# Retention scores of all heads from tokens times (Wk' q), with the attention items among the own units

**Profiler page.** The page is one execution under the profiler, slowest core; times in us unless marked ns, Lnnn a source line. Parts: engine busy times, 40 slices in busy tenths (PEclk is TensorE's granted clock), DMA queues, the critical chain, the costliest instruction groups (busy, mean ns, idle before and its releaser), DMA issues.

```text
span 460.0 us, 8247 instructions; the slowest of 8 cores (453.4 to 460.0 us)
## 1 busy us (share of the span) xinstructions
PE 437.5 (95%) x3466; PEld 419.5 (91%) x3466; DVE 166.4 (36%) x447; ACT 103.0 (22%) x213; POOL 18.2 (4%) x27
## 2 busy tenths in 40 slices
PE   7996999998999999987999999899999999999994
PEld 4986998996899999977999999889999999999994
DVE  3479620226324423655010126645232222221112
ACT  4567030024132222521221022200220010020000
POOL 0000104003000000000000202000000000000000
PEclk8997999999899999998999999999999999999998
DMA  8872119599110128299980599767979899885001
GB/s 234 297 250 71 61 37 307 171 293 231 44 46 28 47 70 262 90 285 327 343 277 1 158 291 371 243 220 252 301 258 293 300 280 297 264 272 183 1 0 48
DMA packets 25428, 89.76 MB, mean 195 GB/s; under 512 B 3100, under 2 KB 3392, under 8 KB 25264
## 3 DMA queue, kind: packets, MB, share of 16 engines
q1 hardware_dynamic: 23728, 84.45, 56.6%
q0 software_dynamic: 1376, 4.49, 3.7%
q10 hardware_dynamic: 288, 0.30, 0.2%
HBM read 87.27 MB, written 1.95 MB: 194 GB/s over the span
## 4 chain that ended last, share of the span: by engine, by line
PE 83%; DMA 6%; DVE 6%; ACT 3%; issue 2%; SPq 1%; DVEq 0%; ACTq 0%
PE own_ps L562 48%; PE big_ps L582 8%; PE big_ps L827 7%; PE own_ps L582 4%; DMA x_raw<-in_x_all 4%; DMA tok_raw<-in_x_tok 2%; PE big_ps L624 2%; PE big_ps L625 2%; PE big_ps L626 2%; PE task_ps L714 2%; PE task_ps L701 1%; PE own_ps L866 1%; DVE tok_lo L1158 1%; PE task_ps L802 1%; DVE gn_rstd L1380 1%
## 5 line engine op out<-in xcount | busy, mean ns | idle before, releaser
L562 PE MATMUL own_ps<-own,w_raw 128*128 128x130 f32 (+1 forms) x416 | 55.9, 292 | 0.8 <-DVE gate_g L1173 0.5
L562 PEld LDWEIGHTS own_ps<-own,w_raw 128*128 128x128 f32 x416 | 52.4, 190 | 3.9 <-issue 2.0
L582 PE MATMUL big_ps<-xt,w_hi 128*128 128x342 f32 x192 | 49.8, 342 | 2.0 <-ACT xt L907 2.0
L582 PEld LDWEIGHTS big_ps<-xt,w_hi 128*128 128x128 f32 x192 | 33.1, 195 | 4.4 <-ACT xt L907 2.5
L1179 DVE TENSOR_TENSOR gate_up<-own_ps,rstd 128x130 f32<-128x130 f32 x44 | 12.9, 293 | 56.5 <-PE own_ps L562 56.4
L582 PE MATMUL own_ps<-xt,w_hi 128*128 128x342 f32 x96 | 31.6, 330 | 0.0
L562 PE MATMUL own_ps<-hn,w_raw 128*128 128x130 f32 x256 | 29.0, 274 | 0.0
L562 PEld LDWEIGHTS own_ps<-hn,w_raw 128*128 128x128 f32 x256 | 28.8, 190 | 0.0
L582 PE MATMUL big_ps<-xt,w_lo 128*128 128x342 f32 x96 | 23.8, 330 | 0.0
L624 PE MATMUL big_ps<-w_hi,xt 128*128 128x256 f32 x64 | 19.3, 302 | 4.3 <-ACT k L922 4.3
L1092 ACT ACTIVATE gate_up<-gate_up 128x130 f32<-128x130 f32 x22 | 6.9, 312 | 67.6 <-DVE gate_up L1179 67.6
(11 more groups left out here) (251 smaller groups left out, 789.5 us busy)
## 6 DMA issues: line engine op xcount, KB each, us to landing
w_raw<-in_w_all SPq DMA_DIRECT2D x62, 512.0 KB, 7.1
w_freed<-in_w_all SPq DMA_DIRECT2D x22, 512.0 KB, 5.6
w_tokens<-in_w_all SPq DMA_DIRECT2D x19, 512.0 KB, 5.5
w_late<-in_w_all SPq DMA_DIRECT2D x19, 512.0 KB, 5.3
x_raw<-in_x_all SPq DMA_DIRECT2D x8, 513.0 KB, 12.1
w_raw<-in_w_qk SPq DMA_DIRECT2D x8, 512.0 KB, 5.4
tok_raw<-in_x_tok SPq DMA_DIRECT2D x8, 512.0 KB, 8.7
w_once<-in_w_all SPq DMA_DIRECT2D x4, 512.0 KB, 13.5
```

Source lines behind the costliest of these rows:

```text
L562: mm = pe.matmul(ps[:, 0:m.shape[1]], w[:, k, :], m, start=first and k == 0, stop=last and k == nk - 1)
L582: mm = pe.matmul(dst[:, 0:PART], w[:, k, :], x[:, k, PART * part:PART * part + PART], start=start, stop=stop)
```

**Timings so far.**

| what | before |
|---|---|
| time, median of 3 (lowest to highest) | 462.6 us (460.63 to 484.48) |
| the profiled execution's own time | 461.82 us |
| its span on the slowest core (all cores) | 460.0 us (453.4 to 460.0) |
| busy: TensorE matmul, weight load | 437.5 us, 419.5 us |
| busy: VectorE, ScalarE, GpSimd | 166.4, 103.0, 18.2 us |
| DMA | 89.76 MB, mean 195 GB/s |
| instructions | 8,247 |

**Task.**

```python
hn = _rms_norm(x, norm_mix)                    # 1024 tokens x 1024
rq, rk, rv, rg, aq, ak, av, gr, ga = split(hn @ w_in)
scores = einsum('nihd,njhd->nhij', rq, rk) * decay
ro = einsum('nhij,njhv->nihv', scores, rv) + cross
s1 = s0 * gamma ** c + einsum('njhd,njhv->nhdv', rk * tail, rv)
o_g = softmax(aq_g @ ak_g.T * 64 ** -0.5 - slopes * dist) @ av_g   # dilated windows
merged = sigmoid(gr) * (norm(ro) * silu(rg)) @ w_ret + sigmoid(ga) * merge(o_g) @ w_att
x = x + merged @ w_out                         # then SwiGLU, residual, final norm
```

**Patch.** The keys of all tokens are no longer computed. For each head, u = Wk' q is formed from the transposed key weights (1024 x 128 per panel) and the core's 128 queries, all four heads interleaved per query, beside 64 columns of the key weights themselves for the state rows. u is split into a high and a low part, and each of eight token tiles is multiplied by it in three passes (token_scores), ahead of each of the first gates. VectorE multiplies a score tile by a table that holds decay and tail of all heads; the split into `mix_hi` and `mix_lo` is one instruction each for a tile. The sample's key product comes from VectorE (sample_key). The attention items go to the ends of panels 14 to 27, one step each. Panels 20 to 33 use three buffers, since the others hold u; later ones use nine more. The tokens are converted during the second set of gates. ScalarE empties the first keys before the squares of the tokens.

```diff
-N_RQ, N_RK, N_RG, N_GR, N_RV, N_GA = 18, 22, 26, 34, 42, 50
+N_RQ, N_RG, N_GR, N_RV, N_GA = 18, 26, 34, 42, 50
+RQ, UQ = (18, 19, 21, 23), (20, 22, 24, 25)
-TOK_AFTER = [N_RG + 6] * TOK_RING + [N_RG + 8 + kt for kt in range(TILES - TOK_RING)]
+LOW, KEPT, FREED, ONCE, TOKENS, LATE = range(4, 6), range(3), range(3, 12), range(12, 16), range(16, 20), range(20, 25)
+FIRST_LOW, FIRST_KEPT = N_V1, UQ[0]
+FIRST_ONCE, FIRST_FREED, FIRST_TOKENS, FIRST_LATE = N_GR, N_GR + 7, N_RV + 12, N_RV + 16
+TOK_AFTER = [N_RG + 2] * TOK_RING + [N_GR + 7] * (TILES - TOK_RING)
-STEP_AT = [((19, LAST), None), ((20, LAST), (21, LAST))]
-STEP_AT += [((N_RK + h, 2 * x), (N_RK + h, 2 * x + 1)) for h in range(HEADS - 1) for x in range(4)]
+STEP_AT = [((N_Q2 + s, LAST), (N_Q2 + s, LAST)) for s in range(ITEMS + 2)]
...
 # panel_done
+            elif n in UQ:
+                eng.wait_ge(big_done, B_QU + UQ.index(n) + 1)
+                eng.wait_ge(u_split, UQ.index(n) + 1)
+                eng.wait_ge(k_dotted, UQ.index(n) + 1)
...
 # TensorE
-            def full_unit(n, b):
-                parts = all_parts(n, b)
+            def keys_on_queries(h):
+                w = whole(UQ[h])
+                own_read(pe, UNIT[RQ[h]])
+                ps = big_slot(B_QU + h)
+                for d in range(KT):
+                    mm = pe.matmul(ps[:, d // 4, P * (d % 4):P * (d % 4) + P], w[:, d, :], q_ret[:, h, 0:P], start=True, stop=True)
+                mm.then_inc(big_done, 1)
+            def token_scores(kt):
+                if kt == 0:
+                    pe.wait_ge(u_split, HEADS + 1)
+                ps = big_slot(B_SC + kt)
+                first, half = MIX_N[0] - MIX_N[kt], MIX_N[0] // 2
+                parts = [(ps[:, 0, 0:MIX_N[kt]], first, MIX_N[0])] if kt else [(ps[:, 0, 0:half], 0, half), (ps[:, 1, 0:half], half, 2 * half)]
+                t = slice(P * kt, P * kt + P)
                 for k in range(KT):
-                    all_products(n, k, parts, (big_done, own_done))
-                    if k < KT - 1:
-                        tasks(n, k)
+                    for x, u in ((xt_hi, u_hi), (xt_hi, u_lo), (xt_lo, u_hi)):
+                        for dst, lo, up in parts:
+                            mm = pe.matmul(dst, x[:, k, t], u[:, k, lo:up], start=k == 0 and x is xt_hi and u is u_hi,
+                                           stop=k == KT - 1 and x is xt_lo)
+                mm.then_inc(big_done, 1)
...
+                if N_RG <= n < N_RG + TILES:
+                    token_scores(n - N_RG)
-                elif N_RK <= n < N_RG:
-                    full_unit(n, B_RK + n - N_RK)
+                elif n in UQ:
+                    keys_on_queries(UQ.index(n))
...
 # ScalarE
-            for k in range(3):
-                x_square(k)
-            act.wait_ge(rstd_ready, 1)
             tokens_out(N_K0, B_K0, k0[:, 0, :], s0_kv[:, 0, :])
             tokens_out(N_K0 + 1, B_K0 + 1, k0[:, 1, :], s0_kv[:, 1, :])
-            for k in range(3, KT):
+            for k in range(KT):
                 x_square(k)
...
+                if n in UQ:
+                    h = UQ.index(n)
+                    ps = big_full(act, B_QU + h)
+                    if h == 0:
+                        act.wait_ge(slice_loaded, 16)
+                        act.activation(u_hi[:, :, HEADS * P:MIX_N[0]], w_slice[:], ACT.Copy).then_inc(u_high, 1)
+                    act.activation(u_heads(u_hi, h), ps.rearrange("p a (b q) -> p (a b) q", q=P), ACT.Copy).then_inc(u_high, 1)
+                if N_RG <= n < N_RG + TILES:
+                    kt = n - N_RG
+                    big_read(act, B_SC + kt)
+                    act.activation(mix_block(mix_hi, kt), mix_f[:, kt % 2, 0:MIX_N[kt]], ACT.Copy).then_inc(mix_high, 1)
+                if N_GR <= n < N_GR + TILES:
+                    kt = n - N_GR
+                    act.wait_ge(big_done, B_SC + TILES)
                     act.wait_ge(tok_loaded[kt % TOK_RING], 16 * (kt // TOK_RING + 1))
                     act.activation(tok_hi[:, kt, :], tok_raw[:, kt % TOK_RING, :], ACT.Copy).then_inc(tok_high, 1)
...
 # VectorE
+            def mix_weights(kt):
...
+                dve.scalar_tensor_tensor(out=dst, in0=src, scalar=key_col2[:, kt:kt + 1], in1=table, op0=ALU.mult, op1=ALU.mult)\
+                   .then_inc(big_free[(B_SC + kt) % 2], 1)
+            def mix_low(kt):
+                dve.wait_ge(mix_high, kt + 1)
+                subtract(mix_block(mix_lo, kt), mix_f[:, kt % 2, 0:MIX_N[kt]], mix_block(mix_hi, kt)).then_inc(mix_split, 1)
+            def u_low(h):
...
+                dve.wait_ge(u_high, h + 2)
+                ps = big_ps[:, (B_QU + h) % 2].rearrange("p a (b q) -> p (a b) q", q=P)
+                subtract(u_heads(u_lo, h), ps, u_heads(u_hi, h)).then_inc(big_free[(B_QU + h) % 2], 1)
+                big_read(dve, B_QU + h)
+                dve.sem_inc(u_split, 1)
+            def sample_key(h):
...
+                dve.wait_ge(w_loaded[SLOT[UQ[h]]], 16 * USE[UQ[h]])
+                dve.scalar_tensor_tensor(out=dot_out[:], in0=flat(raw_of(UQ[h])), scalar=1.0, in1=x_row[:],
+                                         op0=ALU.mult, op1=ALU.mult, accum_out=k_dot[:, h:h + 1]).then_inc(k_dotted, 1)
...
+                if N_RG <= n < N_RG + TILES:
+                    mix_weights(n - N_RG)
+                    mix_low(n - N_RG)
+                elif n in UQ:
+                    u_low(UQ.index(n))
+                    sample_key(UQ.index(n))
```

More of the change, by code:

```diff
@@ L89 @@
 RING, HI = 8, 4
[L90 to L95, removed]
+SPLITS = [N_K0, N_K0 + 1, N_V0, N_V0 + 1]
+LOW, KEPT, FREED, ONCE, TOKENS, LATE = range(4, 6), range(3), range(3, 12), range(12, 16), range(16, 20), range(20, 25)
+FIRST_LOW, FIRST_KEPT = N_V1, UQ[0]
+FIRST_ONCE, FIRST_FREED, FIRST_TOKENS, FIRST_LATE = N_GR, N_GR + 7, N_RV + 12, N_RV + 16
 N_SLOTS = LATE[-1] + 1
@@ L106, in ring_plan @@
                 queue = list(more) + queue
+        if n == FIRST_KEPT:
+            queue = [i for i in queue if i in KEPT]
         i = queue.pop(0)
@@ L118 @@
 SLOT, BEFORE, USE = ring_plan()
-assert [SLOT[n] for n in SPLITS[:4]] == [0, 1, 2, 3] and max(SLOT[n] for n in SPLITS) < RING
-TOK_AFTER = [N_RG + 6] * TOK_RING + [N_RG + 8 + kt for kt in range(TILES - TOK_RING)]
-SPLIT_AT = {N_RK + h: N_RQ + 1 + h for h in range(HEADS)}
-U_RET, U_ATT, U_OUT, U_GU, U_DOWN = 58, 66, 70, 78, 122
-B_K0, B_V0, B_RK, B_U = 0, 2, 4, 8
+assert [SLOT[n] for n in SPLITS] == [0, 1, 2, 3] and all(SLOT[n] in KEPT for n in range(FIRST_KEPT, N_GR))
+TOK_AFTER = [N_RG + 2] * TOK_RING + [N_GR + 7] * (TILES - TOK_RING)
+UNIT = {}
+for _n in range(N_ATT):
+    if _n not in UQ:
+        UNIT[_n] = len(UNIT)
+U_RET, U_ATT, U_OUT, U_GU, U_DOWN = 54, 62, 66, 74, 118
+B_K0, B_V0, B_QU, B_SC, B_U = 0, 2, 4, 8, 16
 MERGED_AT, VAR_AT, SCORE_AT, SPREAD_AT = 34, (48, 52), 56, 60
@@ L152 @@
         PLACED.setdefault(_second, []).append(f"turn{_s - 1}")
[L153 to L156, removed]
 TASK = {}
@@ L169 @@
 N_CONST = 0
-for _name, _w in (("ident", P), ("ones", P), ("mean", P), ("mean_d", P), ("slopes", ITEMS), ("gamma", 2 * HEADS), ("tail", HEADS * TILES),
+for _name, _w in (("ident", P), ("ones", P), ("mean", P), ("mean_d", P), ("slopes", ITEMS), ("gamma", 2 * HEADS),
                   ("eps", 2)):
@@ L205, in tables @@
         small[:, at:at + n] = part[name]
-    decay = np.zeros((HEADS, P, Q_ALL), f)
+    mix = np.zeros((P, MIX_ALL), f)
     for kt in range(TILES):
         diff = t_own[None, PER_TILE * kt:] - t_key[kt][:, None]
+        pairs = np.zeros((P, Q_N[kt], HEADS))
         for h in range(HEADS):
-            decay[h, :, Q_AT[kt]:Q_AT[kt] + Q_N[kt]] = np.where(
-                diff >= 0, np.exp(np.maximum(diff, 0) * log_gamma[h]) * DK ** -0.5, 0)
+            pairs[:, :, h] = np.where(diff >= 0, np.exp(np.maximum(diff, 0) * log_gamma[h]) * DK ** -0.5, 0)
+        last = np.exp((SEQ - 1 - t_key[kt][:, None]) * log_gamma[None, :]).repeat(SLICE, axis=1)
+        mix[:, MIX_AT[kt]:MIX_AT[kt] + HEADS * Q_N[kt]] = pairs.reshape(P, -1)
+        mix[:, MIX_AT[kt] + HEADS * Q_N[kt]:MIX_AT[kt] + MIX_N[kt]] = last
     dist = np.full((P, sum(KEYS_W)), FAR, f)
@@ L227, in tables @@
     sample = (-8.0 * slopes.reshape(GROUPS, AH)[group].T * far[None]).astype(f).reshape(1, -1)
-    return {"c_small": small, "c_decay": decay, "c_dist": dist, "c_sample": np.ascontiguousarray(sample)}
+    return {"c_small": small, "c_mix": mix, "c_dist": dist, "c_sample": np.ascontiguousarray(sample)}
 class Steps:
@@ L334, in build @@
         mix_lo = at(R3 + 11264, "mix_lo", [MIX_ALL], F32R)
[L335 to L338, removed]
+        mix_f = at(R3 + 22528, "mix_f", [2, MIX_N[0]])
+        mix_table = at(R3 + 11264, "mix_table", [MIX_ALL])
+        dot_out = at(R3, "dot_out", [D])
+        gain_row = at(R3 + 4096, "gain_row", [D])
         w_late = at(R3 + 9312, "w_late", [len(LATE), KT, P])
@@ L353, in build @@
         gate_g = at(R4 + 9280, "gate_g", [KT, T])
```

(159 more changed lines are left out.)

79 lines of the change are left out of this document (30 added, 49 removed).

**Predicted.** TensorE was taken to bound the kernel where the change acts. 18 us less work plus 3 at the start, less 15 and 3 of waits, gave about 4 us and a little for the gates: 458 us, range 446 to 468.

**Effect.** The edit saved 0.94% of the run time.

The kernel after the change takes 0.9906 of the time before (interval 0.9889 to 0.9924): about 4.4 us of 461.8 us. The profiled execution took 457.27 us, its span is 455.5 us on the slowest core, 449.9 to 455.5 over the cores. Times and spans compared here leave out the executions, and the cores, in which a die's clock was disturbed; there are some for every kernel here. One correction to the description of the change: the attention items stand at panels 12 to 25 (`N_Q2` is 12), not 14 to 27.

What follows compares the result with a forecast made beforehand.

Steps and rivals of the forecast that it cites:

- Less TensorE work: Key panels give way to score tiles and Wk'q panels: about 60 us removed, 34.6 and 7 added, net 18 us less.
- The start: At the start, emptying the first keys ahead of the squares returns some 3 of TensorE's 4.3 us wait.
- The waits at the four panels that form u: At each Wk'q panel, copies and sample key delay the attention outputs: 3.6 us, four times, 14 to 15 us lost.
- The waits of the other attention steps: At the other attention steps, TensorE waits about 3 us in all for softmax and transposed probabilities.
- The idle time among the gates: Tokens' second half is loaded and split within eight gates instead of sixteen, so most of 5.1 us idle stays.
- The strongest other way: VectorE's queues are longer hidden, overlapping the next unit; nearly all 21 us kept, 442 us; faster by over 2%, chance 0.3.
- The way to a slower kernel: Panel loads, three buffers deep, stall each step by 2 us more: 475 us; slower by over 2%, chance 0.1.

**Why the prediction was right, and where its steps missed.**

The forecast was 458 us, range 446 to 468, a small gain within 2%; measured is 0.9906 (0.9889 to 0.9924) of 461.8 us, about 457.5. The main cause of so small a gain lies between the first own unit (an own unit is a panel's eight matmuls on the core's own columns) and the mixing of the tokens: 16.7 us of TensorE work fell away there, but TensorE is idle for 11.4 us more, because it waits for VectorE at the panels that form u = Wk' q, and it loses 6.5 us more to the half clock that follows these waits. The waits were forecast, the half clock was not. With VectorE's order turned round at these four panels alone, the sample's key and the attention item ahead of the subtraction of u, the stretch fell from 153.7 to 141.2 us. What remains of the gain is mostly the start: with ScalarE's old order put back there the ratio is 0.9966 instead of 0.9906, so some 2.8 of 4.4 us are this reordering.

Point by point:

- Less TensorE work, forecast 18 us net: 16.7 us, from the stretch less its idle and half-clock time (145.2 to 128.5). Scaling the old key panels by the columns of the mixing stage was good enough.
- The start, where ScalarE empties the first keys ahead of its squares, forecast to return some 3 of the 4.3 us that one core's trace shows as TensorE's wait: this wait was 1.6 to 4.3 us over the cores before and is at most 0.4 us after, the median core reaches its first own unit 2.7 us earlier, and putting the old order back cost 2.8 us.
- The waits at the four panels that form u, where ScalarE and VectorE copy u and take the sample's key ahead of the attention outputs whose copy frees TensorE's buffer, forecast 3.6 us four times: they are 5.07, 4.96 and 3.67 us on the slowest core, and the panel after which another of the four follows at once has none. The sum of 13.7 us is near the forecast 14 to 15, but by luck, not by its parts. All three are longer because u is written with steps of 16 bytes: its copies take 1.99 us each where the forecast took 1.05 and 1.22 from contiguous ones. With u stored contiguously they took 1.02 and 1.22, and the waits were 3.4, 3.4 and 1.9 us, the longer two near the forecast 3.6. The Trainium skill (SBUF - State Buffer, Door 1, note on cachelines) states a penalty for each access in a new 16-byte line, and these numbers agree.
- The waits of the other attention steps, forecast 3 us: 1.4 us for the transposed probabilities, and, not in the forecast by name, 1.2 us before the first score tile.
- The idle time among the gates, forecast to stay for the most part: this step failed. Before, TensorE was idle for 5.1 us there on the slowest core, 2.9 of them for the eviction of a gate behind a token conversion and 1.6 for a weight panel; after, 0.2 us are left there on six cores and 1.2 us on two. The first half of the tokens and the panels of the second gates are now loaded during the score tiles, and only the second half of the tokens among the gates; that this is why was read from the trace, not tried.
- The clock was not in the sum at all: this is the step that was missing. After the waits TensorE ran at half clock, an own unit in 3.5 us instead of 1.8; the kernel lost 8.2 us of busy time to it where before it lost 1.7. With products that nothing uses put into the waits the loss was 0.0 on the median core and the ratio 0.977 instead of 0.9906.

The two steps last named, 3 to 5 us better and 6.5 us worse, partly cancel, so it is in part luck that the total came within 1 us. The sum itself, 18 + 3 less 15 less 3, gives 3 as it is written; "about 4" comes from the terms before rounding.

The strongest other way, nearly the whole of the saving kept at 442 us because VectorE's queue would be hidden, did not come. The kernel in which VectorE takes the attention item ahead of u, at 446.0 us in one execution, comes near it. The way to a slower kernel, weight panels that come late, did not come either: after the change no core's TensorE has a wait that ends with a DMA between the start and the mixing.

**What to carry to other kernels.**

When work leaves the bounding engine, look at what its length had hidden: put the small results that free a buffer ahead of the long copies in the other engines' program order. Price a wait of TensorE with the half clock behind it, which here cost 6.5 us beside 11.4 us more of idle time; this is no fixed share, as it was 2.2 us beside 10.0 us of idle time with the attention item ahead of u and 7.4 beside 11.5 with u stored contiguously. Take a copy's duration from a row with the same step between elements. Sum stretches over all cores before the gain is put down to the largest part of a change; here the smallest part, ScalarE's order at the start, brought most of it.

**What the runs showed of the hardware that was not expected.**

Waits of 3.6 to 5.1 us lowered TensorE's granted clock from 2.4 to 1.2 GHz on every core: three times, once for each long wait, for some 7 us (10 us the first time on three of the cores), part of which fell on the next wait and cost nothing. So shortening the waits did not give the clock back in proportion: with waits of 3.8, 3.8 and 2.4 us (the sample's key taken ahead of u) the loss was 5.7 us of busy time, with 3.4, 3.4 and 1.9 us (u stored contiguously) it was 7.4 us, and between single cores of that last run it lay from 4.8 to 9.2 us. A write of 1,024 float32 per partition in steps of 16 bytes took 1.99 us instead of 1.02 us on ScalarE, and 1.99 instead of 1.22 us on VectorE, which also read one operand in such steps.
